# A 384-token expert-mixing step on one core: the first 32 tokens leave the value matmuls, their value rows are gathered and summed on VectorE, and the value matmuls take the value table as the stationary operand

### What is the reference?

```python
def one(xb):                                   # a block of tokens
    q = (xb @ wq).reshape(PEER_BLOCK, PEER_HEADS, 2, PEER_DK)
    s = jnp.einsum("nhpk,pek->nhpe", q, subkeys)
    sv, si = lax.top_k(s, PEER_TOPK)           # 16 of 128, twice
    ...
    fv, fi = lax.top_k(cand, PEER_TOPK)        # 16 of the sums
    ...
    idx = i1 * PEER_NKEYS + i2
    g = jax.nn.softmax(fv.astype(jnp.float32), axis=-1).astype(xb.dtype)
    act = jax.nn.gelu(jnp.einsum("nhed,nd->nhe", U[idx], xb), approximate=False)
    return jnp.einsum("nhe,nhed->nd", g * act, V[idx])
```

### What was edited?

The first 32 tokens (X) keep their place in the score stage and leave the gate matrices and the value matmuls. Their 128 picks are spread over partitions: partition 32 r + t holds 32 of token t's picks. GpSimd fetches the 32 columns of picked V rows by indirect DMA (128 rows of 4 KB each), and their gelus from DRAM, one number each, by 32 further indirect DMAs; VectorE adds gate times gelu times row into ACCX, once in three value tiles from tile 20 on; eight small matmuls with a selection matrix add ACCX to the PSUM banks.

The value matmuls are turned round: V is the stationary operand, in eight chunks of 128 features, and the 352 weights of the remaining tokens move (24 matmuls of 352 columns for a tile, 384 in the first and the last tile). PSUM holds [feature, token], so the copies and transposes at the end of the stage go. The split of V reads its rows with a stride, and VectorE's gate product is cut in two. V has four buffers in place of two. The score loop ends with four more steps that have no gates beside them.

```diff
-S_REST = P - TT * (S_LEVEL1 + S_LEVEL2) - HALVES * 2 * TURNS
+X = 32
+REP = P // X
+GATHERS = PICKS // REP
+TURN0 = X // (2 * BATCH)
+NTURNS = HALVES * TURNS - TURN0
+S_REST = P - TT * (S_LEVEL1 + S_LEVEL2) - 2 * NTURNS
+MAC_FIRST, MAC_STEP = 20, 3
...
+        VRAW = [RAW[:, 0, :], RAW[:, 1, :]] + [URAW[:, k, :, :].rearrange("p a b -> p (a b)") for k in range(2)]
+        VHI, VLO = [*WHI, *UHI], [*WLO, *ULO]
+        VX = [OH[:, D * r:D * r + D] for r in range(4)]
+        ACCX = UT[:, 0, :]
...
+        SD_FLAT = [sd.rearrange("a e t -> (a e t)").unsqueeze(1) for sd in SD]
+        def by_chunk(w):
...
+            return (c + 2) % KC
...
+                    sp.wait_ge(s_xid, 2 * (l + 1))
+                    sp.wait_ge(s_pick, TT * l + 1)
+                    for dst, src in ((ROWX, SPX[:, :]), (GELX, SPE[:, :]), (GATEX, GT.rearrange("p a b -> p (a b)"))):
+                        for r in range(REP):
+                            sp.dma_start(dst[X * r:X * r + X, :], src[0:X, GATHERS * r:GATHERS * r + GATHERS]).then_inc(s_xin, 16)
...
+                def v_load(i, j, ahead=True):
+                    slot_free(s_wlo, P * l + 4 * i + j - 1)
+                    load_gs(l, 2 * i + j // 2, j % 2, j // 2)
+                    if ahead:
+                        load_v(l, i + (j + 2) // 4, (j + 2) % 4)
...
+            def gather_v(l, r):
+                nc.gpsimd.indirect_dma_start(out=VX[r % 4], out_offset=None, in_=V_FLAT,
+                                             in_offset=bass.IndirectOffsetOnAxis(ap=ROWX[:, r:r + 1], axis=0)).then_inc(vx_in[r % 4], 16)
...
+                pool.wait_ge(s_ulo, P * (l + 1) + 2)
+                pool.memset(ACCX, 0.0).then_inc(s_accz, 1)
+                pool.wait_ge(s_xin, 16 * 3 * REP * (l + 1))
+                pool.wait_ge(s_gev, 4 + 4 * NTURNS * (l + 1))
+                for r in range(4):
+                    gather_v(l, r)
                 for k in range(2):
-                    pool.wait_ge(s_uhi, 2 * i + k + 1)
-                    pool.tensor_tensor(ULO[k][:, :], UT[:, k, :], UHI[k][:, :].bitcast(F32), ALU.subtract).then_inc(s_ulo, 1)
+                    pool.wait_ge(s_sst[k], 16 * (P // 2 * (l + 1) + 1))
+                for r in range(GATHERS):
+                    nc.gpsimd.indirect_dma_start(out=WX[:, r:r + 1], out_offset=None, in_=SD_FLAT[l],
+                                                 in_offset=bass.IndirectOffsetOnAxis(ap=GELX[:, r:r + 1], axis=0)).then_inc(s_xg, 16)
+                for r in range(4, GATHERS):
+                    pool.wait_ge(s_mac, 1 + GATHERS * l + r - 3)
+                    gather_v(l, r)
...
+            def v_hi(l, i, j):
+                t = 4 * i + j
+                act.wait_ge(v_in[j], 16 * (P // 4 * l + i + 1))
+                if isinstance(i, int) and t < 2:
+                    act.wait_ge(s_unit, UNIT0[f"v{l}"] + t + 1)
+                elif isinstance(i, int) and t < 4:
+                    act.wait_ge(s_S, P * (l + 1) - 1 + t)
+                else:
+                    act.wait_ge(s_unit, UNIT0[f"v{l}"] + t - 1)
+                nc.scalar.activation(by_chunk(VHI[j]), chunk_view(VRAW[j]), ACT.Copy).then_inc(s_hi, 1)
...
+                    act.wait_ge(s_w, 2 * (P * l + t + 1))
                     act.wait_ge(s_unit, UNIT0[f"v{l}"] + t + 1)
-                    nc.scalar.activation(EHI[k][:, :], SIN_[:, k, :], ACT.Copy).then_inc(s_whi, 1)
-                v = f"v{l}"
+                    nc.scalar.activation(EHI[j % 2][:, X:T], SIN_[:, j % 2, X:T], ACT.Copy).then_inc(s_whi, 1)
+                def v_step(i, j):
+                    w_hi(i, j)
+                    v_hi(l, i + (j + 2) // 4, (j + 2) % 4)
...
+                w_hi(P // 4 - 1, 2)
+                w_hi(P // 4 - 1, 3)
                 if l == 0:
                     hi("c_in", 0, 0)
-                for tile in range(TT):
-                    if tile + 1 < TT:
-                        act.wait_ge(s_vtile, (TT - 1) * l + tile + 1)
-                    else:
...
-                def v_tile(i, k, first=False, last=False):
...
+                def v_tile(i, j, first=False, last=False):
...
                     pe.wait_ge(s_lo, UNIT0[f"v{l}"] + t + 3)
-                    for tile in range(TT):
-                        tok = slice(tile * P, tile * P + P)
-                        for q, (e, w) in enumerate(((EHI, WHI), (EHI, WLO), (ELO, WHI))):
-                            for half in range(2):
-                                ins = nc.tensor.matmul(PS[:, 2 + 2 * tile + half, :], e[k][:, tok],
-                                                       w[k][:, 512 * half:512 * half + 512],
-                                                       start=first and q == 0, stop=last and q == 2)
-                        if last and tile + 1 < TT:
-                            ins.then_inc(s_vtile, 1)
+                    for c_ in range(KC):
+                        if first and bank_of(c_) < 2:
+                            pe.wait_ge(s_gel, P * (l + 1) + 1 + bank_of(c_))
+                        cols = slice(c_ * P, c_ * P + P)
+                        toks = slice(0 if first or last else X, T)
+                        out, e_hi, e_lo = PS[:, bank_of(c_), toks], EHI[j % 2][:, toks], ELO[j % 2][:, toks]
+                        nc.tensor.matmul(out, VHI[j][:, cols], e_hi, start=first, stop=False)
+                        nc.tensor.matmul(out, VHI[j][:, cols], e_lo, start=False, stop=False)
+                        ins = nc.tensor.matmul(out, VLO[j][:, cols], e_hi, start=False, stop=last)
+                        if last and c_ < KC - 1:
+                            ins.then_inc(s_chunk, 1)
                     ins.then_inc(s_unit, 1)
...
+                def gathered():
+                    pe.wait_ge(s_mac, 1 + GATHERS * (l + 1))
+                    for c_ in range(KC):
+                        nc.tensor.matmul(PS[:, bank_of(c_), 0:X], chunk_view(ACCX)[:, c_, :], SELX[:, :], start=False, stop=False)
...
-                    if k < KC:
-                        if k >= 2:
-                            pe.wait_ge(s_res, KC * (2 * l + 1) + k - 1)
-                        if k == 0:
-                            pe.wait_ge(s_gel, P * (l + 1) + 2)
-                        for tile in range(TT):
-                            ins = nc.tensor.transpose(PS[:, k % 2, tile * P:tile * P + P], chunk_view(XS[:, tile, :])[:, k, :], IDENT[:, :])
-                        ins.then_inc(s_at, 1)
-                    if k >= 2:
-                        mean_square(2 * l + 2, k - 2)
+                for j in range(1, 4):
+                    v_tile(0, j)
+                s_quads(pe, 4, P - 8, v_tile)
+                gathered()
+                for j in range(3):
+                    v_tile(P // 4 - 1, j)
+                v_tile(P // 4 - 1, 3, last=True)
+                for k in range(KC):
+                    mean_square(2 * l + 2, k)
...
+            def v_lo(l, i, j):
+                dve.wait_ge(s_hi, UNIT0[f"v{l}"] + 4 * i + j + 1)
+                V.tensor_tensor(by_chunk(VLO[j]), chunk_view(VRAW[j]), by_chunk(VHI[j]).bitcast(F32), ALU.subtract).then_inc(s_lo, 1)
...
                     own.do(V.reciprocal(ZINV, ZSUM))
+                    if tile == 1:
+                        dve.wait_ge(s_xin, 16 * 3 * REP * (l + 1))
                     V.tensor_tensor(GT[:, :, :], EX[:, :, :], ZINV.unsqueeze(2).to_broadcast([P, HEADS, TOPK]), ALU.mult)\
                         .then_inc(s_pick, 1)
...
+                    if tile == 0:
+                        own.do(V.scalar_tensor_tensor(out=FP, in0=ID1, scalar=float(NK), in1=ID2, op0=ALU.mult, op1=ALU.add))
+                        V.tensor_scalar(SPX[:, :], FP, float(l * NK * NK), None, ALU.add).then_inc(s_xid, 1)
+                        V.tensor_scalar(SPE[:, :], FP, float(T), TOK1[:, 0:1], ALU.mult, ALU.add).then_inc(s_xid, 1)
...
-                        one_hots(half, i, 1, at // 2 + i)
...
-                def weigh(i, k, slot, nth):
...
-                    dve.wait_ge(pair_in[slot], 16 * (P // 4 * l + nth + 1))
+                def weigh(i, j):
+                    k, slot = j % 2, j // 2
+                    dve.wait_ge(g_in[k], 16 * (P // 2 * l + 2 * i + slot + 1))
+                    dve.wait_ge(pair_in[slot], 16 * (P // 4 * l + i + 1))
                     score = SIN_[:, k, :].rearrange("p (h t) -> p h t", h=HALVES)
-                    V.tensor_tensor(score, score, GIN[:, slot, :, k, :], ALU.mult).then_inc(s_w, 1)
-                def w_lo(i, k):
-                    g = P * l + 2 * i + k
+                    V.tensor_tensor(score[:, 0, X:HALF], score[:, 0, X:HALF], GIN[:, slot, 0, k, X:HALF], ALU.mult).then_inc(s_w, 1)
+                    V.tensor_tensor(score[:, 1:HALVES, :], score[:, 1:HALVES, :], GIN[:, slot, 1:HALVES, k, :], ALU.mult).then_inc(s_w, 1)
...
+                    g = P * l + 4 * i + j
                     dve.wait_ge(s_whi, g + 1)
```

(99 more changed lines are left out.)

144 lines of the change are left out of this document (77 added, 67 removed).

### Where does the old version spend its time?

How to read it: one execution, slowest core, us unless ns; L and a number is a source line. 1 busy time by engine, 2 the same in 40 slices (tenths; PEclk the granted TensorE clock), 3 DMA queues, 4 the chain that set the end, 5 groups by cost and what they waited for, 6 DMA issues and landing times.

```text
span 3067.9 us, 51618 instructions
## 1 busy us (share of the span) xinstructions
PE 2911.2 (95%) x15772; PEld 2613.0 (85%) x15772; DVE 2027.8 (66%) x3636; ACT 1213.2 (40%) x1639; POOL 660.7 (22%) x293
## 2 busy tenths in 40 slices
PE   4878899999999999999998989999999999999998
PEld 2746899999999978888888889999899988888886
DVE  2333488888899655555556547999989855555555
ACT  2223333333555433333333343433455533333333
POOL 0210044544433400000000004555433430000000
PEclk8859999999999999999999999999999999999999
DMA  6523387775577867777763335555467777777674
GB/s 198 150 86 89 101 234 208 214 220 177 162 207 209 225 214 224 225 225 226 225 209 91 104 96 168 165 163 173 130 195 209 203 222 220 227 224 226 223 225 138
DMA packets 508675, 569.94 MB, mean 186 GB/s; under 512 B 46584, under 2 KB 456468, under 8 KB 508564
## 3 DMA queue, kind: packets, MB, share of 16 engines
q1 hardware_dynamic: 508276, 568.43, 61.5%
q10 hardware_dynamic: 288, 0.13, 0.0%
HBM read 466.05 MB, written 102.37 MB: 185 GB/s over the span
## 4 chain that ended last, share of the span: by engine, by line
issue 65%; PE 19%; POOL 12%; DMA 1%; SPq 1%; DVE 1%; POOLq 0%; ACT 0%; ACTq 0%; DVEq 0%
PE PS L1272 17%; POOL ULO L678 11%; DMA MODR<-in_mod_w_dram 1%; POOL AR L665 0%; PE PS L1067 0%; POOLq L675 0%; SPq L448 0%; DMA RAW<-in_a_out_w_dram 0%; PE PS L1022 0%; PE PS L1006 0%; PE PS L1097 0%; PE PS L1098 0%; PE PS L1099 0%; POOL AR L670 0%; DMA RAW<-in_peer_v_dram 0%
## 5 line engine op out<-in xcount | busy, mean ns | idle before, releaser
L678 POOL TENSOR_TENSOR ULO<-UT,UHI 128x1024 fp32r<-128x1024 f32 x256 | 630.8, 2465 | 1713.3 <-ACT UHI L874 1713.3
L1246 PE MATMUL PS<-HH,UHI 128*128 128x384 f32 x2048 | 700.6, 342 | 14.0 <-POOL ULO L678 14.0
L1248 PE MATMUL PS<-HH,ULO 128*128 128x384 f32 x2048 | 686.4, 335 | 0.0
L1247 PE MATMUL PS<-HL,UHI 128*128 128x384 f32 x2048 | 686.1, 335 | 0.0
L1589 DVE STREAM_TRANSPOSE UT<-URAW 128x1024 f32<-128x1024 f32 x256 | 567.8, 2219 | 171.3 <-ACT UHI L874 62.4
L1424 DVE TENSOR_TENSOR WLO<-RAW,WHI 128x1024 fp32r<-128x1024 f32 x322 | 397.7, 1235 | 241.2 <-ACT WHI L767 240.2
L874 ACT ACTIVATE UHI<-UT 128x1024 fp32r<-128x1024 f32 x256 | 271.3, 1060 | 722.5 <-PE PS L1248 681.6
L1272 PE MATMUL PS<-WHI,EHI 128*128 128x512 f32 x1536 | 474.0, 390 | 3.5 <-DVE WLO L1424 3.5
L1272 PE MATMUL PS<-WHI,ELO 128*128 128x512 f32 x1536 | 473.7, 390 | 0.0
L1272 PE MATMUL PS<-WLO,EHI 128*128 128x512 f32 x1536 | 473.6, 390 | 0.0
L1246 PEld LDWEIGHTS PS<-HH,UHI 128*128 128x128 f32 x2048 | 386.0, 188 | 28.9 <-issue 20.9
(11 more groups left out here) (185 smaller groups left out, 2846.1 us busy)
## 6 DMA issues: line engine op xcount, KB each, us to landing
URAW<-in_peer_u_dram SPq DMA_DIRECT2D x1024, 128.0 KB, 3.0
RAW<-in_peer_v_dram SPq DMA_DIRECT2D x256, 512.0 KB, 4.2
gelu_dram<-GEL SPq DMA_DIRECT2D x256, 192.0 KB, 2.0
AR<-gates_dram SPq DMA_DIRECT2D x128, 384.0 KB, 3.6
SIN_<-gelu_dram SPq DMA_DIRECT2D x256, 192.0 KB, 3.1
gates_dram<-AR SPq DMA_DIRECT2D x80, 512.0 KB, 3.5
MODR<-in_mod_w_dram SPq DMA_DIRECT2D x24, 1024.0 KB, 5.5
MODR<-in_mod_w_dram SPq DMA_DIRECT2D x96, 256.0 KB, 3.3
```

Of the source, the lines that this page charges most:

```text
L678: pool.tensor_tensor(ULO[k][:, :], UT[:, k, :], UHI[k][:, :].bitcast(F32), ALU.subtract).then_inc(s_ulo, 1)
L1246: nc.tensor.matmul(PS[:, k, 0:T], UHI[k][:, cols], HH[:, c_, :], start=c_ == 0, stop=False)
L1247: nc.tensor.matmul(PS[:, k, 0:T], UHI[k][:, cols], HL[:, c_, :], start=False, stop=False)
L1248: ins = nc.tensor.matmul(PS[:, k, 0:T], ULO[k][:, cols], HH[:, c_, :], start=False, stop=c_ == KC - 1)
```

### What were the times without the change?

| what | value |
|---|---|
| time, median of 3 runs | 3066.65 us |
| the profiled execution's own time | 3069.69 us |
| its span | 3067.9 us |
| its mean granted TensorE clock | 0.973 of full |
| PE busy | 2911.2 us (95%), 15772 matmuls |
| PEld (weight loads) busy | 2613.0 us (85%) |
| DVE busy | 2027.8 us (66%) |
| ACT busy | 1213.2 us (40%) |
| POOL busy | 660.7 us (22%) |
| moved by DMA | 569.94 MB, mean 186 GB/s |

### Did it help?

The edit cost 1.7% of the run time.

| | before | after |
|---|---|---|
| time, median | 3066.52 us (3066.23 to 3069.89) | 3117.88 us (3115.90 to 3124.18) |
| ratio, 95% interval | | 1.0168 (1.0151 to 1.0186) |
| span of the profiled execution | 3067.9 us | 3117.5 us |
| PE / DVE / ACT busy | 2911.2 / 2027.8 / 1213.2 us | 2880.9 / 2293.3 / 1492.0 us |
| value stages, first matmul to last | 524.0 + 525.8 us | 561.1 + 547.5 us |

The change makes the kernel slower by about 51 us. The last two lines of the table are worked out from the start times of the value matmuls: the stages grew by 58.8 us and all the rest shrank by 9.2.

A forecast was written before the change was run, and what follows sets the result against it. TensorE was taken to bound both stages. Terms of -58 us (shorter tiles), -5 (gates), -13 (copies and transposes), +3 (selection matmuls) and +15 (collisions) summed to -58: 3009 us, range 2978 to 3055.

The forecast's parts named there:

- The matmul step: Value stage: 352-column matmuls should come every 0.160 us, 24 of them taking 3.83 us a tile against 4.06.
- weight loads set no floor: Value matmuls: eight gate matmuls with a load each take 0.65 us, 0.08 each, so no floor at 0.16 shows.
- the 58 forecast: Value stages of both layers: about 250 tiles at -0.23 us each make -58 us.
- The small terms: Outside the value tiles: gate batches -5 us, copies and transposes about -13, selection matmuls and their wait +3.
- Fewer gates and no copies and transposes at the end: Eight gate batches of 0.65 us fall away, -5 us; copies and transposes at the stage ends go, about -13.
- The eight selection matmuls and their wait: Selection matmuls and their wait, over both layers: by estimate +3 us.
- the allowance for loads and VectorE: Value tiles with gathers beside them: 0.08 us for each of 192 tiles, +15 us.
- 3.7 us of VectorE's work: Value tile: split 2.12 us, ELO 0.54, gate product 0.62 and a third of a 1.24 us accumulation, against PE's 3.83.
- a share of 0.9: DMA in the value stage: from share 0.72 to about 0.9, by the shorter tile and 0.5 MB more in three tiles.
- The rival named for slower: Value stage: late gelu and gate loads, no VectorE slack, 192 tiles at 4.5 us, near 3125 us; slower given 0.13.

The follow-up runs named there:

- the start order: Changed kernel with V tiles 2 and 3 loaded ahead of the last gelu stores and tile 1's weights finished before those tiles' splits: 3116.75 us, ratio 1.0167.
- 256 columns: Kernel turned round alone (all 384 tokens, no gathers or sums), with value matmuls cut to the last 256 of 384 tokens: 2973.45 us in one run.

### Why was the prediction wrong?

**The outcome.** The kernel was forecast to go from 3066.6 to 3009 us and went to 3117.9. The main cause is that the loads of the value stage were issued too late for tiles of 3.80 us: the gelus of a tile are loaded when the ELO of two tiles earlier is done, and under the gathers one landed as much as 6 us after its issue. VectorE stood 152.6 us waiting for gelus, and with 3.48 us of work in each tile it could not catch up, so TensorE stalled 35 us in each layer. With four gelu buffers, the start of the stage put in order and V loaded a tile earlier, with the same gathers, sums and matmuls, the kernel, below called the fastest, took 3000.21 us: 118 us less than the change, and 2.1% less than the kernel before.

**The matmul step was right.** It was forecast at 0.160 us for 352 columns and came every 0.158 us, 3.80 us a tile. That weight loads set no floor there was argued from the gate matmuls; with 256 columns the step was 0.120 us, which shows it. Two stages of 128 tiles at 3.80 us would be 973 us against 1049.8 before, 77 us less, more than the 58 forecast, since a tile took 4.08 us before and not 4.06. The stages took 1108.6 us, 136 above 973: 70 in stalls between tiles 20 and 118, 41 in slower steps, 18 at the start and 6 at the end.

**The small terms were off too.** Fewer gates and no copies and transposes at the end were to give 18 us; everything outside the value stages shrank by 9.2 us with the change and 11.1 in the fastest kernel. The eight selection matmuls and their wait were sized at 3 us for both layers. PE at the end of layer 0's stage:

```profile
1621.68 3.87 PE L1436 MATMUL PS<-SELX,UT 128*128 128x32 f32 x16
...
1626.38 0.50 PE L1393 MATMUL PS<-EHI,WHI 128*128 128x352 f32 x1
1626.68 0.49 PE L1394 MATMUL PS<-ELO,WHI 128*128 128x352 f32 x1
```

They alone take 3.9 us a layer, and the next matmuls come every 0.29 us; with the tile behind them they cost 6.6 and 5.4 us in the two layers. The start stood in no term: the ELO of tile 1 stands on VectorE behind the split of V tile 2, whose load is issued behind the last gelu stores. The first three tiles lost 9.1 and 8.4 us, though the order of that work stands in the diff.

**The step that failed is the allowance for loads and VectorE.** The prediction set 3.7 us of VectorE's work against a tile of 3.83, took this for enough and allowed 0.08 us for collisions in each of 192 tiles, 15 us in all. The term of the sum that was mis-sized is this one: 70 us of stalls and 41 us of slower steps came in its place, some of the latter from the start and the selection matmuls (the matmuls outside the stalls took 1006.5 us against 965.2 for 254 tiles at 3.80). VectorE's 3.7 us were a sum of durations that overlap; its busy time is 3.48 us a tile, so it had more room than was thought. DMA was forecast at a share of 0.9 and stood at 0.73 to 0.76. What was in no term is the time that a load takes from the event that releases it.

How much that matters can be estimated from the rows. A gelu buffer comes free at the end of an ELO, and its next load is issued 0.2 to 0.8 us later. Once it has landed, VectorE needs about 3.0 us until the buffer's next ELO is done (the products 0.5, a split 2.1, the ELO 0.4, from start to start), and 1.2 more if a sum stands between. All this has to fit into two tiles, 7.60 us, so about 4 us are left for the landing, or 3 with a sum. The median landing between 1180 and 1560 us was 3.8 us in the changed kernel, 3.2 without the row gathers and 3.5 without gathers and sums, where no stall was left. Before the change two tiles were 8.16 us and the work between 2.3, which left over 5 us for a landing of 3.1. The estimate itself was not tested, but the kernel with 256 columns, which neither gathers nor sums, bears it out: 3.73 us a tile with VectorE busy for about 3.1.

**A stall costs more than its own length.** The timeline of PE in the changed kernel, around a wait:

```profile
2795.39 0.32 PE L1395 MATMUL PS<-EHI,WLO 128*128 128x352 f32 x1
2798.60 0.66 PE L1393 MATMUL PS<-EHI,UHI 128*128 128x352 f32 x1 [2.89 <-DVE ELO L1865]
...
2799.64 0.49 PE L1393 MATMUL PS<-EHI,UHI 128*128 128x352 f32 x1
2799.94 0.49 PE L1394 MATMUL PS<-ELO,UHI 128*128 128x352 f32 x1
```

After an idle stretch of 2.89 us the step is 0.30 us, the clock's lower level of 1.2 GHz, where it was 0.16 at 2.4. Between the first and the last value matmul of the two stages the granted clock was at half for 51.2 us, against 3.4 before and 10.2 in the fastest kernel. Of the 41 us of slower steps, 22 are in eight tiles whose median step is that of the lower clock, and 18 in 85 tiles whose step was 0.167 us in place of 0.158, a level that began and ended at gaps between matmuls.

**The gathers and the sums add up, and the time of issue decides what they cost.** Without the row gathers the changed kernel took 3054.0 us, with the sums cut to 32 columns 3071.9, without both 3009.1. So the gathers cost 64 us by what they do to other loads and the sums 46 by what they take of VectorE, each with or without the other. With every load issued earlier the same gathers and sums cost nothing that can be seen: 3000.2 us. The rival reading, that VectorE is simply full, fell there: it does all the same work, is busy for 341.4 of 380 us, and TensorE never stops. V a tile earlier alone gave nothing (3117.1 us), the start order alone nothing (3116.8), the gelus ahead alone 44 us (3073.8), and behind that the start order 17 and V 56.

**The rival named for slower was the one that came.** It said that gelus and gates land late under the gathers and VectorE has no slack, near 3125 us; 3117.9 was measured. Its mechanism was right, but that the number is so near is partly luck: it had 192 tiles at 4.5 us, they took 4.28, and the start and the selection matmuls filled part of the gap. Its condition could be read in advance. A load issued two tiles ahead by an in-order chain has one tile of 3.80 us to be issued and to land, and the profile of before gave 3.1 us as its median landing without any gathers. A chance of 0.13 was too low for that.

**Turning the matmuls without dropping tokens would lose by itself**: 3092.8 us with all 384 columns, since 24 matmuls at 0.173 us are 4.16 us against 18 at 0.2267. The gain is all in the 32 columns less.

### What carries over to other kernels?

When a change makes the bound stage shorter, look at what releases each load: a load that is released by the consumer's progress n tiles back has n - 1 shorter periods to land, and its landing time, taken from the rows and with the new traffic added, must be well under that. Here about 4 us of room, or 3 with a sum, against a landing of 3.8 lost everything that the matmuls gained, while two more buffers of 1.5 KB a partition, a start in better order and an issue one tile earlier made a 1.7% loss into a 2.1% gain. When a buffer's release, its load and the work of an engine in order form a round, add them up against the tiles that the round has: traffic and work both lengthen it. Read the engine's work from its busy time, since durations in a profile can overlap. And when several loads are late, mending one may show nothing until the others are mended.

### What did the runs show of the hardware?

- Strided reads cost wherever they stand. A 128x1024 split that reads at a stride of 8 elements takes 2.17 us on VectorE against 1.24 without, and 2.2 against 1.05 on ScalarE; moved to TensorE, a weight load takes 0.34 us in place of 0.19, and the step of a 352-column matmul 0.242 in place of 0.158. The Trainium skill, in "SBUF — State Buffer", section "Door 1: The DMA port swizzle", says that accesses which leave a 16-byte line pay a penalty; a stride of 8 fp32 is 32 bytes, and the runs agree.
- GpSimd and VectorE held each other up: beside GpSimd's product and sum, VectorE's two-input split took 4.25 us in place of 2.15 and ELO 2.61 in place of 0.53. The products of 32 and 320 columns took 0.19 and 0.48 in that timeline, where GpSimd ran no arithmetic; over the whole run the product of 32 columns took 0.48 us on average, against 0.20. The same page of the Trainium skill, section "Who interferes with whom", says that a VectorE instruction with two SBUF inputs contends with a GpSimd instruction that reads SBUF; the run agrees.
- The step at 352 columns had two levels in the changed kernel, 0.158 and 0.167 us, each held for many tiles and changed only across a gap. Of 252 tiles, leaving out the first and last of each layer, 85 ran at the upper level, in the fastest kernel 3. At 256 columns there were two levels as well, 0.120 and 0.131 us. At 384 and 512 columns there was one (0.173, 0.227), but those stages had hardly a gap at which it could change. Its cause is open; it was not tried further.
- The mean of 249 GB/s in the stretch with gathers hides bursts. The profile's DMA line for 1300 to 1400 us, 40 slices, has 2.5 us at 20 GB/s and others at 400:

```profile
GB/s 146 261 400 308 234 43 306 364 316 303 144 360 337 272 148 216 266 291 340 257 20 257 243 372 299 21 72 306 323 286 306 77 224 216 251 383 138 249 293 316
```
